# Interleaving the low-weight products of one feed-forward slab with the next slab's high-weight products

**Trace summary.** One profiled execution on the slowest core, in us unless ns is written; L12 is line 12 of the kernel. 1 busy time (PEld: TensorE's weight loads), 2 busy tenths in 40 slices (PEclk: granted clock), 3 DMA queues, 4 the chain that ended last, 5 costly groups with the idle time before them and its releaser, 6 DMA issues.

```text
span 2370.1 us, 44948 instructions
## 1 busy us (share of the span) xinstructions
PE 2318.4 (98%) x18266; PEld 2282.0 (96%) x18266; DVE 1312.9 (55%) x1477; ACT 913.9 (39%) x960; POOL 184.2 (8%) x220
## 2 busy tenths in 40 slices
PE   7999999999999999999998999999999999999997
PEld 6999999999999999888998999999999999999997
DVE  6554555555555655555654655655555555555554
ACT  4333333333333443444444533443333333333332
POOL 4000000000000510002000200210000000000015
PEclk9999999999999999999999999999999999999998
DMA  5445444544544444336345545445455455445444
GB/s 187 164 161 180 172 171 157 186 163 156 189 165 166 160 170 157 121 125 200 125 164 183 196 154 182 169 176 182 163 191 185 171 172 194 183 164 196 177 168 135
DMA packets 67870, 401.71 MB, mean 169 GB/s; under 512 B 8655, under 2 KB 12615, under 8 KB 32343
## 3 DMA queue, kind: packets, MB, share of 16 engines
q1 hardware_dynamic: 63047, 387.07, 46.3%
q0 software_dynamic: 3696, 11.65, 1.4%
q10 hardware_dynamic: 1056, 1.97, 0.3%
HBM read 391.38 MB, written 9.27 MB: 169 GB/s over the span
## 4 chain that ended last, share of the span: by engine, by line
PE 94%; DVE 3%; ACT 1%; issue 1%; POOL 1%; DMA 0%; DVEq 0%; SPq 0%; ACTq 0%; POOLq 0%
PE bank L1338 31%; PE bank L1344 30%; PE bank L1339 30%; DVE w_lo L893 1%; ACT w_hi L547 1%; PE bank L317 1%; DVE x_lo L898 0%; PE bank L1456 0%; POOL scratch L525 0%; PE bank L1598 0%; PE bank L1454 0%; DVE scratch L1246 0%; DVE hT L1324 0%; PE bank L1609 0%; PE bank L1433 0%
## 5 line engine op out<-in xcount | busy, mean ns | idle before, releaser
L547 ACT ACTIVATE w_hi<-raw 128x2048 fp32r<-128x2048 f32 (+1 forms) x404 | 705.5, 1746 | 1248.0 <-PE bank L1344 1198.2
L893 DVE TENSOR_TENSOR w_lo<-raw,w_hi 128x2048 fp32r<-128x2048 f32 (+1 forms) x404 | 845.0, 2091 | 478.3 <-ACT w_hi L547 478.3
L1338 PE MATMUL bank<-x_hi,w_hi 128*128 128x264 f32 (+1 forms) x3456 | 894.5, 293 | 16.3 <-DVE x_lo L898 11.6
L1339 PE MATMUL bank<-x_lo,w_hi 128*128 128x264 f32 (+1 forms) x3456 | 883.5, 289 | 0.0
L1338 PEld LDWEIGHTS bank<-x_hi,w_hi 128*128 128x128 f32 x3456 | 656.0, 190 | 30.9 <-issue 11.1
L1339 PEld LDWEIGHTS bank<-x_lo,w_hi 128*128 128x128 f32 x3456 | 656.4, 190 | 0.1
L1338 PE MATMUL bank<-y_hi,w_hi 128*128 128x264 f32 (+1 forms) x2368 | 598.0, 287 | 6.1 <-DVE y_lo L1234 5.6
L1339 PE MATMUL bank<-y_lo,w_hi 128*128 128x264 f32 (+1 forms) x2368 | 596.5, 287 | 0.0
L1344 PE MATMUL bank<-x_hi,w_lo 128*128 128x264 f32 (+1 forms) x3456 | 472.1, 288 | 0.0
L1338 PEld LDWEIGHTS bank<-y_hi,w_hi 128*128 128x128 f32 x2368 | 447.1, 189 | 7.5 <-DVE y_lo L1234 6.9
L1344 PEld LDWEIGHTS bank<-x_hi,w_lo 128*128 128x128 f32 x3456 | 449.2, 189 | 0.0
(11 more groups left out here) (272 smaller groups left out, 871.8 us busy)
## 6 DMA issues: line engine op xcount, KB each, us to landing
raw<-in_w_in SPq DMA_DIRECT2D x176, 1024.0 KB, 4.8
raw<-in_w_out SPq DMA_DIRECT2D x128, 704.0 KB, 4.1
raw<-in_w_proj SPq DMA_DIRECT2D x52, 1024.0 KB, 4.8
raw<-in_w_merge SPq DMA_DIRECT2D x32, 1024.0 KB, 4.8
raw<-in_w_o SPq DMA_DIRECT2D x16, 1024.0 KB, 4.8
scratch<-in_state_in POOLq DMA_DIRECT2D x8, 512.0 KB, 4.2
out_state_s<-scratch POOLq DMA_DIRECT2D x8, 512.0 KB, 5.4
hT<-in_xT SPq DMA_DIRECT2D x4, 560.0 KB, 7.3
```

The source lines that it names most:

```text
L547: act.activation(w_hi[:, b, 0:kt * P], raw[:, b, 0:kt * P], ACT.Copy).then_inc(hi_split, 1)
L893: dve.tensor_tensor(w_lo[:, b, 0:kt * P], raw[:, b, 0:kt * P], w_hi[:, b, 0:kt * P].bitcast(F32), ALU.subtract).then_inc(lo_split, 1)
L1338: pe.matmul(out, w, x[0][:, k, 0:T], start=(k == ks[0]), stop=False)
L1339: pe.matmul(out, w, x[1][:, k, 0:T], start=False, stop=False)
```

**Old kernel.**

- time, median of 3 runs (lowest to highest): 2370.15 us (2370.07 to 2372.05)
- the profiled execution's own time; its span: 2371.81 us; 2370.1 us
- PE busy (matmuls): 2318.4 us, 98%, 18266 instructions
- VectorE, ScalarE, GpSimd busy: 55%, 39%, 8%
- DMA: 401.71 MB, mean 169 GB/s
- chain that ended last: PE 94%, DVE 3%, ACT 1%, issue 1%, POOL 1%
- mean granted TensorE clock: 0.99

**Task.**

```python
def half_ffn(h, g, w_in, w_out):
    u = rmsnorm(h, g) @ w_in
    a, b = jnp.split(u, 2, axis=-1)
    return h + 0.5 * ((jax.nn.silu(a) * b) @ w_out)

hp = half_ffn(hp, ffn1_norm[l], ffn1_w_in[l], ffn1_w_out[l])
...
hp = half_ffn(hp, ffn2_norm[l], ffn2_w_in[l], ffn2_w_out[l])
```

**Modification.** In the FFNs all slabs but the first two of each `w_in` stage at a pass's start and the first two of each `w_out` stage go through `slabs_in_turn`. There a slab's `kt` products with `w_lo` are no longer issued behind its own `2 * kt` products with `w_hi`, but one after each of the first `kt` products with `w_hi` of the next slab, which has the other bank. The last `kt` products with `w_hi` follow by themselves. `slab_done` is raised by the slab's last product with `w_lo`, as before. The waits of ScalarE, VectorE and the DMA queue are not touched.

```diff
+            def high(half, b, kt, x, T, previous=None):
+
+                pe.wait_ge(bank_free, 2 * half + b - 1)
+                pe.wait_ge(hi_split, 2 * half + b + 1)
+                if previous is not None:
+                    last_half, last_b = previous
+                    pe.wait_ge(lo_split, 2 * last_half + last_b + 1)
+                for n in range(2 * kt):
+                    k = n // 2
+                    pe.matmul(bank[b][:, 0:T], w_hi[:, b, k * P:(k + 1) * P], x[n % 2][:, k, 0:T], start=(n == 0), stop=False)
+                    if previous is not None and n < kt:
+                        low_product(last_half, last_b, n, kt, x, T)
+
+            def low_product(half, b, k, kt, x, T):
+                m = pe.matmul(bank[b][:, 0:T], w_lo[:, b, k * P:(k + 1) * P], x[0][:, k, 0:T], start=False, stop=(k == kt - 1))
+                if k == kt - 1:
+                    m.then_inc(slab_done, 1)
+
+            def slabs_in_turn(half0, first, end, kt, x, T):
+
+                high(half0 + first, 0, kt, x, T)
+                high(half0 + first, 1, kt, x, T, previous=(half0 + first, 0))
+                with pe.Fori(first + 1, end) as i:
+                    high(half0 + i, 0, kt, x, T, previous=(half0 + i - 1, 1))
+                    high(half0 + i, 1, kt, x, T, previous=(half0 + i, 0))
+                pe.wait_ge(lo_split, 2 * (half0 + end - 1) + 2)
+                for k in range(kt):
+                    low_product(half0 + end - 1, 1, k, kt, x, T)
+
...
-                    with pe.Fori(i0, FC) as i:
-                        for b in range(2):
-                            slab(h0 + i, b, KD, x, T)
+                    slabs_in_turn(h0, i0, FC, KD, x, T)
                     h1 = h0 + FC
                     slab(h1, 0, FC, s, T, ready=lambda k: pe.wait_ge(slo_done, f0 + c * FC + k + 1))
                     slab(h1, 1, FC, s, T)
-                    with pe.Fori(1, KD // 2) as i:
-                        for b in range(2):
-                            slab(h1 + i, b, FC, s, T)
+                    slabs_in_turn(h1, 1, KD // 2, FC, s, T)
```

**Outcome.** Slower: a run takes 4.1% more time than it did.

| | before | after |
|---|---|---|
| time, median | 2370.11 us | 2468.47 us (2468.05 to 2469.28, 4 runs) |
| span of the profiled execution | 2370.1 us | 2466.3 us |
| matmuls; PE busy | 18266; 2318.4 us, 98% | 18266; 2383.1 us, 97% |
| mean granted clock | 0.99 | 0.992 |

The ratio is 1.0414, 95% interval 1.04 to 1.0427: 98.4 us by the medians, 96.2 us by the spans. Neither the number of products nor the clock changed.

What follows compares the result with a forecast made beforehand. TensorE was taken as the bound in both feed-forwards. Waits of 46 us (w_in) and 42 us (w_out) add 88 us, with nothing for the bank change: 2458 us, 8 in 10 between 2376 and 2476.

Steps and rivals of the forecast that it cites:

- The main cause: Both feed-forwards: each slab is done only 16 or 11 products before its new w_hi is needed, so TensorE waits; 88 us more.
- The chain and the count: Last low product to next slab: 2.42 us against 17 spacings (w_in), 1.94 against 12 (w_out); 78 and 48 slabs per feed-forward.
- the wait of a `w_in` slab: TensorE's wait for the new w_hi: 0.23 us in the first feed-forward, 0.36 in the second; 46 us over all such slabs.
- `w_out`: TensorE's wait per w_out slab: 0.39 us in the first feed-forward, 0.49 in the second; 42 us over all such slabs.
- how long after the last low product's start ScalarE begins: First part of the chain at a slab's end: 0.33 us for w_in, 0.39 us for w_out.
- the hand-over from ScalarE to TensorE with the restart: Last part of the chain: about 0.05 us hand-over plus 0.12 us by which the weight load leads its matmul.
- The bank change counted as nothing: Between interleaved products: alternating banks start the next product no sooner than 0.13 us, as within a bank; 0 us saved.
- the strongest way to a faster kernel: Alternate banks remove about 15 ns per interleaved spacing: 103 us saved less 88 of waits, about 2355 us; chance of faster 0.12.

**Why the prediction was right.**

**The main cause, forecast and shown.** The change made the kernel 4% slower because it finished each slab later relative to the next use of its weight buffer. ScalarE may refill a slab's high-weight buffer only when that slab's last low product is done. In the order of before a whole slab of 48 or 33 products ran meanwhile; in the new order only the last 16 or 11 high products of the running slab do. The refill (1.92 or 1.38 us and its hand-overs) is longer than these, so TensorE waits at 252 slabs for some 0.3 to 0.5 us each, some 96 us in all, where the kernel lost 98. With the interleaved order kept and the buffer released after its last high product, the kernel took 2371.09 us against 2468.47 with the change and 2371.15 without it, measured beside it. With two low products behind each of the first high products, which releases the slab 24 or 16 products ahead, it took 2373.86 us. With the interleaving taken out and the late release kept it took 2468.22 us.

**The chain and the count.** The prediction took the chain from the last low product over ScalarE's split to the next slab's first product as 2.42 us for `w_in` slabs against 17 product spacings, and 1.94 us for `w_out` slabs against 12. It found waits in all four cases (two kinds of slab, two feed-forwards), 78 `w_in` and 48 `w_out` slabs in each feed-forward, and 88 us in sum. The trace shows exactly 252 such waits and 96 us between the spans; the medians differ by 98 us. The time of 2458 us was 10 us short.

**The term that was mis-sized** is the wait of a `w_in` slab: 0.23 and 0.36 us were forecast for the two feed-forwards, about 0.29 and 0.395 were measured, which over 78 slabs each is 7 of the 8 us between 88 and 96. `w_out` was near (0.39 and 0.49 forecast, 0.405 and 0.485 measured). Inside it stand two terms: how long after the last low product's start ScalarE begins, and the hand-over from ScalarE to TensorE with the restart. For `w_in` the prediction set 0.33 and 0.17 us, together 0.50. In the changed kernel they take turns: 0.33 and 0.24 us at one slab, 0.39 and 0.16 at the next, together 0.57 and 0.55. So 0.33, read at one slab end, was paired with the shorter hand-over, which goes with 0.39. For `w_out` the row that was read happened to show 0.39, and 0.39 + 0.17 = 0.56 met the same sum: that it came out near was the luck of the row. The trace of before shows both starts among its `w_in` slabs; at the slab ahead of the one that was read, the last of five low products starts at 328.82 us and ScalarE 0.39 later:

```profile
328.31 0.80 PE L1344 MATMUL bank<-x_hi,w_lo 128*128 128x280 f32 x5
...
329.21 1.92 ACT L547 ACTIVATE w_hi<-raw 128x2048 fp32r<-128x2048 f32 x1 [4.00 <-PE bank L1344]
```

Why two successive slabs differ stays open. The longer hand-over is that of the slab at the head of TensorE's loop, and its waits, 126 of 252, are ended by "issue" and not by ScalarE in the trace. The loop's jump back is not the reason by itself, since the first pass, which no jump back precedes, has it too: at the first loop of the new order 47.38 - 0.13 - (45.09 + 1.92) = 0.24 us.

```profile
45.09 1.92 ACT L547 ACTIVATE w_hi<-raw 128x2048 fp32r<-128x2048 f32 x1 [5.98 <-PE bank L1368]
...
47.38 0.28 PE L1368 MATMUL bank<-x_hi,w_lo 128*128 128x280 f32 x1
```

**The bank change counted as nothing: right.** The sign hung on this term, since alternating banks might have shortened each spacing. Before, the product behind a change of bank at a slab's end started 0.13 us after its predecessor, as within a bank, and the prediction went by that. In the changed kernel 30 alternating spacings took 0.129 us each, no less than before. With the early release, which removes the waits, the ratio to the kernel before is 1.0002, at best 0.9992: 1.9 us over some 7,270 alternating products (164 slabs x 31 + 104 x 21), so a bank change saves at most 0.3 ns. What the prediction called the strongest way to a faster kernel supposed that alternating banks takes about 15 ns off a spacing, a figure that no row gave.

**What to carry to other kernels.**

Before moving work past a point that releases a buffer, take from the trace the chain from that release to the buffer's next use, and compare it with the work that is left to cover it; a producer busy for 37% of the span, as ScalarE here, can still make the bound engine wait. Read such a chain at two successive slabs at least: where buffers alternate, its parts can too. Release each buffer at its own last reader: here the high weights of a `w_in` slab could be overwritten 32 products before the slab was done, and a semaphore of their own took the time back from 2468.47 to 2371.09 us. Whether an order of issue helps by itself is soonest read from the start-to-start spacing on either side of a change that is already in the trace.

**What the runs showed of the hardware.**

Successive accumulating products of 128 x 128 weights in fp32r have the same spacing whether they stay in one PSUM bank or alternate between two: 0.129 us at 280 columns both ways.

The spacing at the full clock is longer than the columns ask for, and the bank is not why. The kernel before has a stretch at the lower clock, behind a wait of TensorE of 7.9 us (for VectorE's `small_r`). Its windows (stretch: us, busy time and count of PE, PEld, DVE, ACT, POOL, granted clock, DMA share, GB/s) and two lines of its timeline:

```profile
1262.50:1265.00 2.50, 2.50 (x13) 2.50 (x13) 1.12 (x3) 0.00 (x0) 0.00 (x0) 0.50 0.00 0
1266.00:1267.40 1.40, 1.40 (x14) 1.40 (x13) 0.00 (x0) 0.00 (x0) 0.00 (x0) 1.00 0.00 0
```

```profile
1262.45 0.42 PE L1338 MATMUL bank<-x_hi,w_hi 128*128 128x264 f32 x1
...
1265.10 0.42 PE L1338 MATMUL bank<-x_hi,w_hi 128*128 128x264 f32 x1
```

At a granted clock of 0.50, the level of 1.2 GHz, 12 spacings took 2.65 us, 0.221 each: 264 columns at 1.2 GHz are 0.220. At 1.00, the level of 2.4 GHz, the spacing at 264 columns is 0.121 where the columns alone would be 0.110, and at 280 columns 0.129 instead of 0.117. The Trainium skill, "TensorE: Matmul & The Clock Gate", section "Wait — 56ns, not 53.3ns?", gives for back-to-back matmuls columns over the clock alone at 1.2 GHz and about 2.5 ns more at 2.4 GHz. The trace agrees at the lower level; at the upper one the rest is some 11 to 12 ns here, where every product has a weight load of its own (18266 of each), and the measurement decides. What it is made of no run here tells; changing banks does not remove it.

Behind a wait for its weights TensorE loses more than the recorded wait: the second product starts 0.22 to 0.23 us after the recorded start of the first (339.45 to 339.67, 345.90 to 346.13 in the changed kernel), against 0.129 in the stream, and to 0.01 us the same at all 252 waits.
